# The last chunks ahead of each layer norm are multiplied by token halves

## The edit

In the last tile ahead of a norm, the last 3 chunks (4 at `down3`) are multiplied for half 0 first, and then for half 1. The first product of a later chunk's second pass is what now frees the ring buffer of the chunk ahead of it. VectorE sums, aggregates, centres and scales half 0 alone, then (not at `down3`) splits one weight chunk that was split earlier before, and then does the same for half 1; ScalarE takes the two roots one at a time. The counts of `x_cols` are per half. At `down3` VectorE norms all four column blocks of half 0 ahead of half 1, and the output leaves in eight transfers, one for each half and block of 512 columns. The steps of other work that TensorE took between these chunks (`side`) are no longer called there.

```diff
@@ -75,6 +75,7 @@
 
 WIDTHS = {"bkv": 2 * P, "va": 384, "vm": 384, "om": 384}
 W_KIF = 64 + 8 + 12
+LATE, LAST = 3, 4
 MIXED = (0, 1, 2, 6, 7, 3, 4, 5)
 MIXED2 = (4, 5, 0, 1, 2, 3, 6, 7)
@@ -568,11 +569,12 @@
             tile_loads("wout3", I["w_out_3"], 0, order=MIXED)
             tile_loads("up3", I["w_up_3"], 0)
             tile_loads("down3", I["w_down_3"], 0)
-            for c in range(4):
-                sp.wait_ge(x_cols, 4 * 5 + c + 2)
-                sp.dma_start(out.rearrange("(t p) c -> p t c", p=P)[:, :, c * TW:(c + 1) * TW],
-                             xtok[:, :, c * TW:(c + 1) * TW]).then_inc(out_written, 16)
-            sp.wait_ge(out_written, 4 * 16)
+            for e in range(2):
+                for c in range(4):
+                    sp.wait_ge(x_cols, 4 * 10 + 4 * e + c + 1)
+                    sp.dma_start(out[e * P:(e + 1) * P, c * TW:(c + 1) * TW], xtok[:, e, c * TW:(c + 1) * TW])\
+                      .then_inc(out_written, 16)
+            sp.wait_ge(out_written, 8 * 16)
 
 
         posi = area(2048, P)
@@ -604,7 +606,7 @@
 
                 pe.wait_ge(lo_ready[g % RING], g // RING + 1 + more)
 
-            def tile(kind, u, g, more, chunks, src, width, opens=None, side=None, halves=False, at=0, normed_next=False):
+            def tile(kind, u, g, more, chunks, src, width, opens=None, side=None, halves=False, at=0, normed_next=0):
 
                 for c in range(chunks):
                     s = (g + c) % RING
@@ -632,19 +634,21 @@
                         if c == chunks - 1:
                             last.then_inc(tile_done[u], 1)
                         continue
-                    if normed_next and c == chunks - 1:
+                    if c == chunks - normed_next:
                         for e in range(2):
-                            for k in range(CH):
-                                wv = [v[:, s, k, 0:width] for v in (w_hi, w_lo)]
-                                first, end = products(ps[:, 2 * u + e, 0:width], [v[:, k, e * P:(e + 1) * P] for v in x], wv,
-                                                      False, k == CH - 1)
-                                if k == 0 and e == 0:
-                                    first.then_inc(w_used[(g + c - 1) % RING], 1)
+                            for b in range(c, chunks):
+                                s = (g + b) % RING
+                                if e == 0 and b > c:
+                                    chunk(g + b, more)
+                                x = src(b, s)
+                                for k in range(CH):
+                                    wv = [v[:, s, k, 0:width] for v in (w_hi, w_lo)]
+                                    first, end = products(ps[:, 2 * u + e, 0:width], [v[:, k, e * P:(e + 1) * P] for v in x], wv,
+                                                          False, b == chunks - 1 and k == CH - 1)
+                                    if k == 0 and (b > c) == e:
+                                        first.then_inc(w_used[(g + b - 1) % RING], 1)
                             end.then_inc((half_done, tile_done[u])[e], 1)
-                        if side is not None:
-                            next(side)
-                            next(side)
-                        continue
+                        return
                     for k in range(CH):
                         if turning and k == 1:
                             transpose_x(range(c + 1, c + 3), True)
...
@@ -744,8 +748,12 @@
             def transpose_x(groups, normed):
 
                 for g in groups:
-                    if normed and (g % 2 == 0 or g == 1):
-                        pe.wait_ge(x_cols, n.next(x_cols))
+                    if normed and g < 2:
+                        pe.wait_ge(x_cols, n.now(x_cols) + 3 + g)
+                    elif normed and g % 2 == 0:
+                        pe.wait_ge(x_cols, n.now(x_cols) + 4 + g)
+                        if g == 6:
+                            n.now(x_cols, 10)
                     elif g % 2 == 0 and not normed:
                         pe.wait_ge(x_landed[g // 2], 16)
                     pe.wait_ge(xTp_used, max(0, n.now(xTp_used, 1) - 3))
@@ -1230,17 +1238,17 @@
                     turn_merged(3)
                 pe.wait_ge(m_split, c // 2 + 1)
                 return stationary(m_hi, m_lo)(c, s)
-            project("wo", "T", merged, norm=True)
+            project("wo", "T", merged, norm=LATE)
 
             project_opening("cvg0")
             side = second_mixers()
             project("cvg1", "F", side=side, halves=True)
             project("qkv", "F", side=side, halves=True)
             project("z", "F", side=side, halves=True)
-            project("wout2", "T", in_parts((1, 1, 2, 2, 3, 3, 4, 4)), side=side, halves=True, norm=True)
+            project("wout2", "T", in_parts((1, 1, 2, 2, 3, 3, 4, 4)), side=side, halves=True, norm=LATE)
             project_opening("gu", kind="wide")
             pe.wait_ge(h_primed, AHEAD)
-            project("down2", "T", hidden, norm=True)
+            project("down2", "T", hidden, norm=LATE)
 
             side = third_mixers()
             project_opening("qkm", side=side)
...
@@ -1292,22 +1300,25 @@
                     last = act.activation(h_hi[:, s], hid[:, rows:rows + CH, :], ACT.Copy)
                 last.then_inc(hi_ready[s], 1)
 
-            def splits(sec, u, it, hidden=False, before=None, side=None, every=1, halves=False, final=False):
+            def splits(sec, u, it, hidden=False, before=None, side=None, every=1, halves=False, final=False, normed=False):
 
                 for c in range(AHEAD, AHEAD + sec.chunks):
                     if before is not None:
                         before(c - AHEAD)
+                    if normed and c == AHEAD + sec.chunks - 2:
+                        ln_root(0)
                     split(sec.chunk(u, c), sec.more(it), c % sec.chunks * CH if hidden and not (final and c >= sec.chunks) else None)
                     if side is not None and (c - AHEAD) % every == every - 1:
                         next(side)
                         if halves:
                             next(side)
 
-            def pass_by(*names, hidden=False, unroll=False, side=None, every=1):
+            def pass_by(*names, hidden=False, unroll=False, side=None, every=1, norm=False):
 
                 for name in names:
                     for t, u, it in tiles_of(act, plan[name], unroll):
-                        splits(plan[name], u, it, hidden, side=side, every=every, final=hidden and t == plan[name].n - 1)
+                        last = norm and t == plan[name].n - 1
+                        splits(plan[name], u, it, hidden, side=side, every=every, final=hidden and last, normed=last)
 
             def root_table():
@@ -1506,10 +1517,10 @@
                                           ACT.Sqrt, bias=eps, scale=scale)
                     last.then_inc(root_ready, 1)
 
-            def ln_roots():
+            def ln_root(e):
 
                 act.wait_ge(var_ready, n.next(var_ready))
-                act.activation(stat[:, 28:30], stat[:, 26:28], ACT.Sqrt, bias=eps_ln).then_inc(std_ready, 1)
+                act.activation(stat[:, 28 + e:29 + e], stat[:, 3 + 2 * e:4 + 2 * e], ACT.Sqrt, bias=eps_ln).then_inc(std_ready, 1)
 
             for g in range(AHEAD):
                 split(g)
...
@@ -1890,7 +1901,7 @@
                         before(c - AHEAD)
                     if side is not None and (c - AHEAD) % every == every - 1:
                         next(side)
-                    if not final or c < AHEAD + sec.chunks - 1:
+                    if not final or c < AHEAD + sec.chunks - 2:
                         split(sec.chunk(u, c), sec.more(it), c % sec.chunks * CH if hidden and not (final and c >= sec.chunks) else None)
                     if halves and side is not None:
                         next(side)
@@ -2061,31 +2072,44 @@
                 dve.wait_ge(root_ready, n.next(root_ready, heads // 2))
                 link(dve.reciprocal(dst, dst))
 
-            def centred(c):
-
-                for t in range(2):
-                    xv = xtok[:, t, c * TW:(c + 1) * TW]
-                    last = stt(xv, xv, stat[:, 2 + 2 * t:3 + 2 * t], ln_gb[:, 0, c * TW:(c + 1) * TW], ALU.subtract, ALU.mult)
-                last.then_inc(dve_order, 1)
-
-            def scaled(c, parts=1):
-
-                dve.wait_ge(dve_order, n.next(dve_order))
+            def centred(c, e):
+
+                xv = xtok[:, e, c * TW:(c + 1) * TW]
+                stt(xv, xv, stat[:, 2 + 2 * e:3 + 2 * e], ln_gb[:, 0, c * TW:(c + 1) * TW], ALU.subtract, ALU.mult)\
+                    .then_inc(dve_order, 1)
+
+            def scaled(c, e, parts=1):
+
                 wide = TW // parts
                 for a in range(c * TW, (c + 1) * TW, wide):
-                    for t in range(2):
-                        xv = xtok[:, t, a:a + wide]
```

(90 more changed lines are left out.)

## The program it belongs to

```python
def layer_norm(x, g, b):
    xf = x.astype(jnp.float32)
    mu = jnp.mean(xf, -1, keepdims=True)
    var = jnp.mean(jnp.square(xf - mu), -1, keepdims=True)
    y = (xf - mu) * lax.rsqrt(var + LN_EPS) * g.astype(jnp.float32) + b.astype(jnp.float32)
    return y.astype(x.dtype)
...
# first layer; DEEPNORM_ALPHA = 2 ** 0.25
out = merged @ w_o
return _layer_norm(DEEPNORM_ALPHA * x + out, ln_g, ln_b)
# the other layers do the same after their mixers and after their feed-forward products
```

## Baseline

| What | us |
|---|---|
| median of 3 runs (lowest to highest) | 3454.56 (3454.45 to 3456.94) |
| span of the profiled execution | 3455.7 |
| TensorE busy in it | 3411.2 (99%) |
| VectorE busy | 2210.9 (64%) |
| ScalarE busy | 1630.2 (47%) |
| from one weight split of ScalarE to the next in the last tile (one chunk) | 3425.80 to 3428.52: 2.72 |
| last split ahead of the end, on VectorE (`w_lo`, then `h_lo`) | 3430.13 for 1.23, 3431.27 for 0.69 |
| split of a weight chunk on VectorE at the first norm (`w_lo`) | 1.23 |

### One profiled run, no edit

The page is one execution under the profiler, slowest core; times in us unless marked ns, Lnnn a source line. Parts: engine busy times, 40 slices in busy tenths (PEclk is TensorE's granted clock), DMA queues, the critical chain, the costliest instruction groups (busy, mean ns, idle before and its releaser), DMA issues.

```text
span 3455.7 us, 50651 instructions
## 1 busy us (share of the span) xinstructions
PE 3411.2 (99%) x20440; PEld 3036.0 (88%) x20440; DVE 2210.9 (64%) x2892; ACT 1630.2 (47%) x1921; POOL 6.3 (0%) x9
## 2 busy tenths in 40 slices
PE   8999999999999999999999999999999999999998
PEld 8998998888889999888888888899999888888886
DVE  6777655555568986565455566777766644456676
ACT  4445544444434443544444455543444454555554
POOL 0000000000000000000000000000000000000000
PEclk9999999999999999999999999999999999999999
DMA  6555566666655532556666666655556566666664
GB/s 194 147 166 152 156 193 202 193 194 205 217 172 163 156 91 74 183 168 185 193 187 188 187 212 194 185 153 161 152 146 211 162 187 194 189 205 195 195 194 148
DMA packets 324192, 609.04 MB, mean 176 GB/s; under 512 B 28253, under 2 KB 42591, under 8 KB 322728
## 3 DMA queue, kind: packets, MB, share of 16 engines
q1 hardware_dynamic: 317640, 587.45, 56.3%
q10 hardware_dynamic: 6368, 19.01, 1.4%
HBM read 604.29 MB, written 2.10 MB: 175 GB/s over the span
## 4 chain that ended last, share of the span: by engine, by line
PE 93%; DVE 4%; ACT 1%; issue 1%; DMA 1%; SPq 0%; ACTq 0%; DVEq 0%
PE ps L599 21%; PE ps L600 21%; PE ps L601 21%; PE ps L622 16%; PE ps L630 8%; DVE xtok L1823 1%; DVE arena L1823 1%; DVE w_lo L1817 1%; PE ps L1107 1%; DVE arena L1817 1%; PE ps L1126 1%; DMA ring<-in_w_in 1%; PE ps L1123 0%; PE ps L808 0%; PE ps L779 0%
## 5 line engine op out<-in xcount | busy, mean ns | idle before, releaser
L1817 DVE TENSOR_TENSOR w_lo<-ring,w_hi 128x1024 fp32r<-128x1024 f32 (+2 forms) x1136 | 1366.4, 1209 | 1011.3 <-ACT w_hi L1290 832.8
L1290 ACT ACTIVATE w_hi<-ring 128x1024 fp32r<-128x1024 f32 (+2 forms) x1136 | 1183.0, 1047 | 1533.8 <-PE ps L599 1161.8
L599 PE MATMUL ps<-x_both,w_hi 128*128 128x256 f32 x2368 | 682.9, 288 | 1.5 <-DVE w_lo L1817 0.9
L601 PE MATMUL ps<-x_both,w_lo 128*128 128x256 f32 x2368 | 671.3, 283 | 0.0
L600 PE MATMUL ps<-x_both,w_hi 128*128 128x256 f32 x2368 | 671.2, 283 | 0.0
L622 PE MATMUL ps<-x_both,w_hi 128*128 128x512 f32 x2432 | 610.0, 393 | 0.4
L622 PEld LDWEIGHTS ps<-x_both,w_hi 128*128 128x128 f32 x2432 | 437.3, 189 | 80.3 <-DVE x_both L1817 1.6
L599 PEld LDWEIGHTS ps<-x_both,w_hi 128*128 128x128 f32 x2368 | 455.2, 192 | 6.9 <-issue 5.4
L600 PEld LDWEIGHTS ps<-x_both,w_hi 128*128 128x128 f32 x2368 | 455.4, 192 | 0.7 <-issue 0.5
L601 PEld LDWEIGHTS ps<-x_both,w_lo 128*128 128x128 f32 x2368 | 455.0, 192 | 0.0
L630 PEld LDWEIGHTS ps<-x_both,w_lo 128*128 128x128 f32 x2432 | 331.3, 190 | 23.3
(11 more groups left out here) (356 smaller groups left out, 3238.6 us busy)
## 6 DMA issues: line engine op xcount, KB each, us to landing
ring<-in_w_in SPq DMA_DIRECT2D x416, 512.0 KB, 3.6
ring<-in_w_down SPq DMA_DIRECT2D x216, 512.0 KB, 4.4
ring<-in_w_gate_up SPq DMA_DIRECT2D x176, 512.0 KB, 3.8
ring<-in_w_up SPq DMA_DIRECT2D x128, 512.0 KB, 3.8
ring<-in_w_out SPq DMA_DIRECT2D x64, 512.0 KB, 4.3
ring<-in_w_branch SPq DMA_DIRECT2D x36, 512.0 KB, 4.1
ring<-in_w_in SPq DMA_DIRECT2D x48, 384.0 KB, 3.2
ring<-in_w_o SPq DMA_DIRECT2D x32, 512.0 KB, 4.4
```

The source lines that it names most:

```text
L599: first = pe.matmul(out, left[0], right[0], start=start, stop=False)
L601: return first, pe.matmul(out, left[1], right[0], start=False, stop=stop)
L1290: last = act.activation(w_hi[:, s, :, 0:width], ring[:, s, :, 0:width], ACT.Copy)
L1817: return dve.tensor_tensor(o, a, b, op)
```

## Measured

The kernel needs nearly the same time, 0.21% less.

The changed kernel takes 3448.38 us (median of 20 runs, 3445.36 to 3452.59); the kernel before, in runs beside it, 3455.93 us. The ratio is 0.9979, 95% interval 0.9973 to 0.9985: some 7.3 us faster (5 to 9 us by the interval; the two medians are 7.55 us apart). Its profiled execution took 3445.36 us, the shortest of the 20.

The account below looks back on a forecast made before the run. The prediction took TensorE's waits for VectorE at the layer norms as the bound, 5.0 us in all. It took 2.0 us from four middle norms and 3.3 at the end, 5.3 us off 3454.56: 3449.3 us, range 3446.5 to 3452.5.

Parts of the forecast that it names:

- What bounds the kernel here: At the layer norms TensorE waits for VectorE, 5.0 us in all, the most that four norms can give back.
- 0.5 us for each middle norm: At each middle norm, transposes start about 4.1 us after the products' end instead of 4.60; 2.0 us in four.
- Only the start of the transposes counts: At the four middle norms, the gain was priced by the transposes' earlier start alone: 0.5 us each.
- 3.0 us from the earlier start at the end: At the last norm, VectorE starts 4.1 us earlier against the products' end; the last piece is ready 3.0 us earlier.
- The head start of 4.1 us: At the end, VectorE's work starts 5.44 us, not 1.36, before the products' end, so 4.1 us earlier.
- The bubbles of smaller dependent steps: At the end, VectorE's work stays some 14.2 us plus about 1 us for smaller dependent steps.
- 0.3 us from the smaller last transfer: At the output, a last transfer of half the size may give 0.3 us.
- The last chunk comes in time: At the end, the last weight split ended at 3431.96, before the fourth chunk is wanted about 3432.3; TensorE should not stall.
- The way to a slower kernel: Split and first half's norm delay the second half over 2 us per middle norm, last chunk late: about 3458 us.
- The chances: For the whole kernel: faster by over 0.2% 0.2, within 0.2% 0.76, slower 0.04.
- The time itself: For the whole kernel: 3449.3 us, 5.3 us off 3454.56, range 3446.5 to 3452.5.

## Looking back

### Why the prediction was right, and which terms were mis-sized

The main cause: VectorE's layer norm of the first token half now runs while TensorE still multiplies the second half, so less VectorE work is left behind the last product. At each of the four middle norms, the next section's transposes start 3.80 us after the filler matmuls start where it was 4.60 (3.2 us in four). At the end VectorE finishes 9.9 us after the last product where it was 13.5 (3.6 us), and the last transfer, half as large, lands 0.3 us sooner. That is 7.1 us, and the measured difference is 7.3 us by the ratio of 0.9979 (interval 0.9973 to 0.9985; the medians are 3455.93 and 3448.38 us, 7.55 apart). With the middle norms alone changed the kernel was 3.1 us faster, with the last norm alone 2.8 us, each with an interval from 6.2 us faster to 0.3 slower, so these times alone show neither part, and the stretches in the traces do: from the second norm's fillers to the third's, at full clock throughout in both, it is 742.37 us before and 741.58 now (742.36 with the last norm alone changed, 741.57 with the middle norms alone), and from the last product's end to the end of the span 16.6 us before and 12.8 now.

- **What bounds the kernel here: right.** The forecast was that TensorE waits at the norms for VectorE, 5.0 us in all, and that this caps what four norms can give. The waits fell to 0.8 us and gave 3.2.
- **0.5 us for each middle norm: the mechanism was right, the size was 0.8.** The forecast had half 1 start 0.9 us after the products, behind a weight split; it started 0.66 us after the fillers' start, because half 0's work and the split took 4.55 us and not 3.5 + 1.23. The chain of one half then took 3.14 us up to the transposes, as forecast (3.1). So 0.66 + 3.14 = 3.80 us where about 4.1 was forecast, and four times 0.3 is 1.2 us of the miss. (The forecast's own 0.9 and 3.1 make 4.0; it went on with 4.1.)
- **Only the start of the transposes counts: right, though not argued.** The forecast priced each norm by when its transposes start, and gave nothing for the second wait of 0.26 us, which stood ahead of every second group of transposes and is gone now. It gave nothing back: from the first transposes to the next product it is 1.99 us before and after.
- **3.0 us from the earlier start at the end: 3.6.** The head start of 4.1 us was right. The bubbles of smaller dependent steps were put at 1 us and are 0.5: the work is 15.33 us, and it was 14.8 before, not the 14.2 that the forecast took from the chain of waits. That chain's last VectorE row is the operation before the last one; its sibling, which starts at 3451.8, is hidden behind the queue's entry. This misread end did not enter the forecast of the gain, which was the head start less the bubbles: 4.1 - 1 there (put as 3.0), 4.1 - 0.5 as it was.
- **0.3 us from the smaller last transfer: right.** The transfers land after 2.4 us at 256 KB and 2.7 us at 512 KB; with four large transfers put back in the changed kernel, the span ended 3.2 us behind VectorE's last operation and not 2.8. The forecast gave no rows for its 0.3. In the Trainium skill, "DMA: Bandwidth & Descriptors", section "Anatomy of one DMA — SWDGE (gpsimd) path", a transfer issued by GpSimd costs a fixed 2.0 us or so and its bytes at 436 GB/s (for 256 KB more an estimated 0.6 us, by these figures of the skill's page). No run here shows that path: these transfers are issued by SyncE, and 256 KB more cost 0.3 us.
- **The last chunk comes in time: right.** TensorE's products at the end ran without a stall: half 0's first operation on VectorE starts at 3425.39, and the last product ends at 3430.80, 5.4 us or four chunks of 1.36 us later.
- **The way to a slower kernel** (the first half's norm and the split hold up the second by over 2 us) did not come about with three chunks by halves. It did in a kernel that kept the half-wise norms but multiplied only the very last chunk by halves: half 1 started 3.4 us after the fillers, the transposes 6.52, and it took 3466.45 us, 10.7 us more than before. The forecast's figure for this way, about 3458 us, came without a sum; one chunk instead of three turned out worse.
- **The chances** were 0.76 for a change within 0.2% and 0.2 for a faster kernel. The terms added to 5.3 us (0.15%) where 7.1 (0.21%) would have been right, so the measured 0.21% lies just on the side that was given 0.2, with an interval (0.15% to 0.27%) on both sides of the border.
- **The time itself** came closer than the terms deserve. The forecast of 3449.3 us is 0.9 above the measured 3448.38, but it was counted from 3454.56, the median of three runs, and twenty runs of the kernel before gave 3455.93. The gain was 5.3 us in the forecast and 7.55 by the measured medians, so 2.2 short; the low starting point made up 1.4 us of that, which is luck.

A rival was that the excess came from TensorE's clock, since the profiled execution of before had a granted clock below 1.00 in four windows of 100 us and the one of after in one. It explains the 5 us by which the two profiles (3455.7 and 3443.6 us) differ beyond the 7.1 us, and not the 7.1 us. Between the first and the second norm's fillers it was 505.11 us before and 499.98 in the changed kernel, of which 0.8 is the norm; but with the last norm alone changed, and the middle ones as before, it was also only 500.77 us, so the other 4.3 us come with the execution and not with the change. As to the medians, at a mean granted clock of 0.997 the changed kernel took 3446.7 to 3448.8 us (6 of 20 runs) and the kernel before 3454.0 to 3456.3 (14 of the 27 timed beside the experiments), 7 to 8 us apart. Six of the 20 runs of the changed kernel had 0.998 and none of those 27, so that some tenths of a microsecond up to about one come from the clock stays open.

### What to carry to other kernels

Where a row-wise norm stands between two matrix products, order the last chunks by row halves, so that one half's norm runs under the other half's products. The number of chunks must cover the first half's whole chain: three chunks (4.08 us, of which 3.89 were left when VectorE started) covered all but 0.66 us of 4.55, and one chunk (1.36 us) turned the same change into a loss of 10.7 us. Count what then stands between the halves, and read the end of an engine's work from its last start, not from a chain that merges rows.

### What the runs showed of the hardware

- A half-wise norm behind one chunk left TensorE waiting 2.90 us behind 3.61 us of filler matmuls. At two of the four places its clock fell to half within that wait, for 6.8 and 3.4 us by the windows (eight transposes 1.26 and 1.25 us); at the other two it stayed full (0.93). At no norm of the kernel before, where the wait is 0.98 us, did it fall (0.53 or 0.54 us for four transposes).
- Not every spell at half clock stands behind a wait. In the kernel before, the granted clock is 0.66 in the 5 us from 1135, where TensorE shows busy for all 5 us, and for 4.96 of the 5 us ahead of them. The spells of one program differ from run to run: over 20 runs of the changed kernel the mean granted clock went from 0.996 to 0.998 and the time from 3452.6 to 3445.4 us. One profile before and one after can thus differ by several microseconds that no code made.
- Cutting VectorE's operations into chains of one half cost little: the same two halves took 15.33 us one after the other and 14.8 us interleaved. A fused operation on 128 x 512 whose successor reads its result takes 0.725 us from start to start (a pair from 3437.07 to 3438.52), and four interleaved ones took 0.69 each (3445.61 to 3448.38).
